# Moving only the used rows of the second expert stage, by a list of row numbers with a bound

**Trace summary.** One profiled execution on the slowest core, in us unless ns is written; L12 is line 12 of the kernel. 1 busy time (PEld: TensorE's weight loads), 2 busy tenths in 40 slices (PEclk: granted clock), 3 DMA queues, 4 the chain that ended last, 5 costly groups with the idle time before them and its releaser, 6 DMA issues. The chain is left out here.

```text
span 4408.0 us, 51781 instructions
## 1 busy us (share of the span) xinstructions
PE 3621.0 (82%) x18146; PEld 2901.7 (66%) x18146; DVE 2642.3 (60%) x3034; ACT 1978.5 (45%) x2427; POOL 788.5 (18%) x679
## 2 busy tenths in 40 slices
PE   5999799478677599995899998885789748999982
PEld 3877566477654488884777776464577637777771
DVE  3264377366556699896444332788433338888875
ACT  2153055344321477774222231573444216777762
POOL 0010300233220022222100000232342011111113
PEclk7999999689887799997999998597899869999996
DMA  5254430544245799997422222242421819999995
GB/s 204 69 206 164 165 121 11 139 126 134 96 150 199 258 387 396 391 397 264 130 79 70 85 73 78 74 146 98 139 68 42 181 56 366 392 392 392 392 345 202
DMA packets 448484, 846.06 MB, mean 192 GB/s; under 512 B 90855, under 2 KB 196519, under 8 KB 442155
## 3 DMA queue, kind: packets, MB, share of 16 engines
q1 hardware_dynamic: 409374, 733.76, 47.4%
q0 software_dynamic: 26704, 92.08, 6.0%
q10 hardware_dynamic: 12224, 17.83, 1.1%
HBM read 702.15 MB, written 136.70 MB: 190 GB/s over the span
## 5 line engine op out<-in xcount | busy, mean ns | idle before, releaser
L1453 DVE TENSOR_TENSOR exp_w_rest<-exp_raw,exp_w_top 128x2048 fp32r<-128x2048 f32 x402 | 912.5, 2289 | 189.2 <-ACT exp_w_top L1359 187.1
L1359 ACT CAST exp_w_top<-exp_raw 128x2048 fp32r<-128x2048 f32 x402 | 768.2, 1916 | 260.8 <-DMA exp_raw<-in_moe_w 107.3
L1260 PE MATMUL exp_up<-exp_w_top,exp_xt_top 128*128 128x512 f32 x1072 | 426.3, 398 | 8.4 <-DVE exp_xt_rest L1458 5.5
L1262 PE MATMUL exp_up<-exp_w_top,exp_xt_rest 128*128 128x512 f32 x1072 | 423.0, 395 | 0.0
L1261 PE MATMUL exp_up<-exp_w_rest,exp_xt_top 128*128 128x512 f32 x1072 | 421.9, 394 | 0.0
L3693 PE MATMUL proj_acc<-proj_h_top,proj_w_top 128*128 128x512 f32 (+1 forms) x848 | 331.5, 391 | 14.0 <-DVE proj_h_rest L3586 8.2
L3695 PE MATMUL proj_acc<-proj_h_top,proj_w_rest 128*128 128x512 f32 (+1 forms) x848 | 320.8, 378 | 0.0
L3694 PE MATMUL proj_acc<-proj_h_rest,proj_w_top 128*128 128x512 f32 (+1 forms) x848 | 320.8, 378 | 0.0
L1260 PEld LDWEIGHTS exp_up<-exp_w_top,exp_xt_top 128*128 128x128 f32 x1072 | 204.5, 191 | 53.0 <-issue 10.5
L1262 PEld LDWEIGHTS exp_up<-exp_w_top,exp_xt_rest 128*128 128x128 f32 x1072 | 203.8, 190 | 44.9
L1261 PEld LDWEIGHTS exp_up<-exp_w_rest,exp_xt_top 128*128 128x128 f32 x1072 | 204.5, 191 | 43.6
(11 more groups left out here) (583 smaller groups left out, 8280.0 us busy)
## 6 DMA issues: line engine op xcount, KB each, us to landing
exp_raw<-in_moe_w SPq DMA_DIRECT2D x210, 1024.0 KB, 13.4
exp_raw<-in_w_gate SPq DMA_DIRECT2D x64, 1024.0 KB, 11.7
exp_raw<-in_w_up SPq DMA_DIRECT2D x64, 1024.0 KB, 10.7
exp_raw<-in_w_down SPq DMA_DIRECT2D x64, 1024.0 KB, 11.4
proj_raw<-in_w_in SPq DMA_DIRECT2D x39, 1024.0 KB, 5.3
proj_raw<-in_w_mod SPq DMA_DIRECT2D x24, 1024.0 KB, 4.9
scratch_rows<-exp_y POOLq DMA_DIRECT2D x35, 512.0 KB
gdn_x<-scratch_g_t SPq DMA_DIRECT2D x16, 768.0 KB, 7.9
```

The lines of the kernel that those rows point to most:

```text
L1260: pe.matmul(out, l_top, w_top[s][:, cs], start=(kk == 0), stop=False)
L1262: last = pe.matmul(out, l_rest, w_top[s][:, cs], start=False, stop=(kk == n_k - 1))
L1359: act.copy(w_top[slot(at, u, Q)][:, :], raw[slot(at, u, R)][:, :]).then_inc(top_done, 1)
L1453: dve.tensor_tensor(w_rest[s][:, :], raw[slot(at, u, R)][:, :], w_top[s][:, :].bitcast(F32), ALU.subtract).then_inc(rest_done, 1)
```

**Timings so far.**

| | before |
|---|---|
| median of 3 runs | 4414.98 us (4413.22 to 4415.23) |
| profiled execution, its own time | 4409.68 us |
| span of the profile | 4408.0 us |
| granted TensorE clock, mean of the span | 0.899 |
| TensorE, VectorE, ScalarE, GpSimd busy | 82%, 60%, 45%, 18% |
| software DMA queue | 26704 packets, 92.08 MB |
| first gather of the second expert stage | at 3632.0 us |
| first and last store of its results | 3691.4 and 4336.5 us |

**Computes.**

```python
def hier_moe(x, w_group, b_group, w_expert, b_expert, w1, w3, w2):
...
    A = T * TOP_K_INNER
    order = jnp.argsort(eid)
...
    padded = (counts + MOE_BLOCK - 1) // MOE_BLOCK * MOE_BLOCK
...
    row_tok = jnp.zeros((n_rows,), jnp.int32).at[dest].set(tok[order])
...
    def expert_block(args):
        xb, e = args
        hid = jax.nn.silu(xb @ w1[e]) * (xb @ w3[e])
        return hid @ w2[e]

    ys = lax.map(expert_block, (xs, blk_exp)).reshape(n_rows, D_)
    out = jax.ops.segment_sum(ys * row_gate[:, None], row_tok, num_segments=T)
```

**Modification.** The table `tok_of` is filled with 2048 (`NO_TOKEN`) in place of 0, and the gathers of the second expert stage get a bound of 1,023, above which a row is left out; `xe` is zeroed once at the start. The numbers of the result rows are made on VectorE: block times 128 plus the partition, from a new constant, plus a large number where the token is 2048 or more. Results go out by an indirect DMA over these numbers with a bound, in place of a plain store of the block. `diff_attention` writes zeros to all 48 blocks of `rows2`, not to the last 16. The first expert stage calls the same function without `extra` and `row_no`.

```diff
--- before.py
+++ after.py
@@ -1023,7 +1023,10 @@
 NT2 = SEQ // P
 
 
-def experts(nc, name, k, blocks, tok_of, x_n, w_gate, w_up, w_down, gates=None, acc=None, rows_out=None, extra=None):
+NO_TOKEN = 2 * SEQ
+
+
+def experts(nc, name, k, blocks, tok_of, x_n, w_gate, w_up, w_down, gates=None, acc=None, rows_out=None, extra=None, row_no=None):
 
 
 
@@ -1065,11 +1068,15 @@
         ht_rest = [ph.sb(f"ht_rest{i}", [P, KF, P], F32R) for i in range(2)]
         y = ph.sb("y", [P, 2, D])
         tab = ph.sb("tab", [1, 64], I32)
+        row_base = ph.sb("row_base", [P, total])
+        unused = ph.sb("unused", [P, total])
+        row_all = ph.sb("row_all", [P, total], U32)
         up_ps = [ph.ps(f"up{i}", [P, 2, BANK]) for i in range(FH)]
         t_hid = ph.ps("t_hid", [P, BANK])
         t_x = ph.ps("t_x", [P, BANK])
         y_ps = ph.ps("y_ps", [P, D])
         tab_in = ph.sem("tab_in")
+        rows_made = ph.sem("rows_made")
         w_in = [ph.sem(f"w_in{i}") for i in range(R)]
         top_done = ph.sem("top_done")
         rest_done = ph.sem("rest_done")
@@ -1092,7 +1099,7 @@
 
         def over_extra(eng, body):
 
-            eng.wait_ge(tab_in, 32)
+            eng.wait_ge(tab_in, 48)
             count = eng.value_load(tab[0:1, 62:63], min_val=0, max_val=more_blocks)
             with eng.Fori(0, more_blocks // 2) as i:
                 for par in range(2):
@@ -1125,6 +1132,8 @@
             def _(sp):
 
                 sp.dma_start(ib_all[:, 0:total], tok_of.rearrange("b p -> p b"), allow_slow_non_contiguous=True).then_inc(idx_in, 16)
+                if row_no is not None:
+                    sp.dma_start(row_base[:, :], row_no).then_inc(tab_in, 16)
                 if gates is not None:
                     sp.dma_start(gb_all[:, :], gates.rearrange("b p -> p b"), allow_slow_non_contiguous=True).then_inc(idx_in, 16)
 
@@ -1171,7 +1180,13 @@
 
             @block.gpsimd
             def _(pool):
+                if extra is not None:
+                    pool.memset(xe[:, :, :], 0.0)
                 pool.wait_ge(idx_in, 32 if gates is not None else 16)
+
+                def skip(n):
+
+                    return {} if extra is None else {"bounds_check": n - 1, "oob_is_err": False}
 
                 def gather(b, par):
 
@@ -1180,7 +1195,7 @@
                     pool.tensor_copy(ib[:, par:par + 1], ib_all[:, bass.ds(b, 1)])
                     pool.drain()
                     pool.indirect_dma_start(out=xe[:, par, :], out_offset=None, in_=x_n,
-                                            in_offset=bass.IndirectOffsetOnAxis(ap=ib[:, par:par + 1], axis=0)).then_inc(xe_in[par], 16)
+                                            in_offset=bass.IndirectOffsetOnAxis(ap=ib[:, par:par + 1], axis=0), **skip(SEQ)).then_inc(xe_in[par], 16)
 
                 def prepare_store(b, par):
 
@@ -1189,6 +1204,9 @@
                         pool.tensor_copy(gb[:, par:par + 1], gb_all[:, bass.ds(b, 1)])
                         pool.drain()
                         pool.sem_inc(gates_done, 1)
+                    if row_no is not None:
+                        pool.tensor_copy(ob[:, par:par + 1], row_all[:, bass.ds(b, 1)])
+                        pool.drain()
 
                 def store(b, par):
                     pool.wait_ge(y_act, b + 3)
@@ -1198,7 +1216,8 @@
                         pool.indirect_dma_start(out=acc, out_offset=bass.IndirectOffsetOnAxis(ap=ob[:, par:par + 1], axis=0),
                                                 in_=y[:, par, :], in_offset=None, compute_op=ALU.add).then_inc(stored, 16)
                     else:
-                        pool.dma_start(rows_out[bass.ds(b * P, P), :], y[:, par, :]).then_inc(stored, 16)
+                        pool.indirect_dma_start(out=rows_out, out_offset=bass.IndirectOffsetOnAxis(ap=ob[:, par:par + 1], axis=0),
+                                                in_=y[:, par, :], in_offset=None, **skip(total * P)).then_inc(stored, 16)
 
                 def end_store(b):
 
@@ -1211,9 +1230,11 @@
                     prepare_store(b, par)
                     store(b - 1, 1 - par)
                 if extra is not None:
-                    pool.memset(ib_all[:, total:total + 1], 0)
+                    pool.memset(ib_all[:, total:total + 1], NO_TOKEN)
                     pool.drain()
                 gather(0, 0)
+                if row_no is not None:
+                    pool.wait_ge(rows_made, 1)
                 prepare_store(0, 0)
                 gather(1, 1)
                 gather(2, 0)
@@ -1446,6 +1467,14 @@
                 dve.sem_inc(xt_done, 1)
                 dve.sem_inc(hid_done, FH)
                 dve.sem_inc(y_dve, 2)
+                if row_no is not None:
+                    dve.wait_ge(idx_in, 16)
+                    dve.wait_ge(tab_in, 48)
+                    dve.tensor_scalar(unused[:, :], ib_all[:, 0:total], float(SEQ), float(2 * total * P), ALU.is_ge, ALU.mult)
+                    dve.drain()
+                    dve.tensor_tensor(row_all[:, :], unused[:, :], row_base[:, :], ALU.add)
+                    dve.drain()
+                    dve.sem_inc(rows_made, 1)
 
                 def rest(at, u):
                     s = slot(at, u, Q)
@@ -4450,7 +4479,7 @@
 
             @block.gpsimd
             def _(pool):
-                pool.memset(zrow[:, :], 0).then_inc(zeroed, 1)
+                pool.memset(zrow[:, :], NO_TOKEN).then_inc(zeroed, 1)
                 for t in range(NT2):
                     pool.wait_ge(sq_done, t + 1)
                     pool.tensor_scalar(stat[:, 1, t:t + 1], stat[:, 0, t:t + 1], 1.0 / D, EPS, ALU.mult, ALU.add).then_inc(ms_done, 1)
@@ -4662,6 +4691,7 @@
         "levels0": np.concatenate(levels, 1), "levels1": np.concatenate([x.T for x in levels], 1),
         "causal": np.where(col <= row, 0.0, NEG), "dist": np.arange(SEQ)[None] - i32[:, None],
         "slopes": np.tile(slopes / ATT_SCALE, (P, 1)), "route_tab": tab,
+        "block_rows": np.arange(N_BLOCKS2)[None] * P + i32[:, None],
     }
     return {n: np.ascontiguousarray(a, dtype=np.float32) for n, a in out.items()}
 
@@ -4726,7 +4756,7 @@
                       (1, a["w_mod_2"][0], a["b_mod_2"][0], s["mod2"], 0)])
         diff_attention(nc, "da", k, s["qk_t"], s["vga"][:, 0:512], [a[n][0] for n in ("lam_q1", "lam_k1", "lam_q2", "lam_k2")],
                        c["rope_cos"], c["rope_sin"], s["o_da"],
-                       [s["images"].rearrange("i (p a) c -> (i p) (a c)", a=2), s["moe1"], s["rows2"][N_EXP2 * P:]])
+                       [s["images"].rearrange("i (p a) c -> (i p) (a c)", a=2), s["moe1"], s["rows2"]])
         delta_rule(nc, "gdn", k, s["g_t"], s["vga"][:, 1024:1040], a["a_log"][0].rearrange("d h -> (d h)"),
                    a["dt_bias"][0].rearrange("d h -> (d h)"), [c["levels0"], c["levels1"]], s["g_rows"],
                    [s["coupled"][i] for i in range(4)], [s["images"][i] for i in range(8)], [s["o_fwd"], s["o_rev"]])
@@ -4750,7 +4780,7 @@
         toks = s["tok_of"].rearrange("(b p) a -> b (p a)", p=P)
         weights = [a[n][0] for n in ("moe_w1_2", "moe_w3_2", "moe_w2_2")]
         experts(nc, "exp2", k, N_EXP2, toks, s["h1_n"], *weights,
-                rows_out=s["rows2"], extra=(EXTRA, s["extra"], s["used"]))
+                rows_out=s["rows2"], extra=(EXTRA, s["extra"], s["used"]), row_no=c["block_rows"])
         finish(nc, "fin2", k, s["h1"], mod("mod2", 5), a["final_g_2"], out, rows=s["rows2"], dest=s["dest"], gates=s["gate2"])
 
 
```

**Outcome.** Run time stayed within half a per cent, down by 0.4%.

The time fell from 4413.22 us to 4392.84 us, medians of five runs each (4408.87 to 4415.23 and 4390.16 to 4394.71). The ratio of the runs is 0.996, with a 95% interval of 0.9948 to 0.9971 (0.9954 by the medians). The profiled execution took 4392.62 us, its span is 4390.4 us, 17.6 us under that of before.

The account below looks back on a forecast made before the run. Transfers were taken to set the second expert stage's pace, with TensorE right behind. Half of TensorE's 24 us, 12 us, plus perhaps 3 us, less 1 or 2, gave 4401 us from 4413, range 4390 to 4413.

Parts of the forecast that it names:

- Main cause: transfers set the pace of the second expert stage, and the change took bytes from them: Second expert stage: 7.34 MB per block at 392 GB/s takes 18.7 us, TensorE right behind; the change removes about 20.4 MB.
- TensorE has some 24 us to give back: Second expert stage: TensorE has only 3.1 to 4.7 us per 100 to give back, some 24 us over 590 us.
- I count half, 12 us: Second expert stage: half of TensorE's 24 us comes, as part of its wait is the order of work on VectorE.
- The bytes alone would be worth 45 us: Second expert stage: some 0.57 MB less per block would alone be worth 1.4 us per block, 45 us in all.
- First gathers and extra blocks, 3 us, less 1 or 2 for the new load: Second expert stage: lighter first gathers and three extra blocks give perhaps 3 us; small load and row arithmetic take 1 or 2.
- Storing by row numbers is free on GpSimd: Second expert stage: the scatter needs about 0.4 us more on GpSimd than the block store, where GpSimd is idle.
- The 32 more blocks of zeros cost nothing in the attention stage: Attention stage: 16.8 MB of added zeros cost nothing, as transfers stand nearly idle, share 0.03, and nothing reads them.
- the forecast's way to a slower end at 4429 us: Zeros, 43 us of transfers, delay attention's loads 14 us; skipped rows still cost queue slots; chance of slower 0.07.

**Why the prediction was right, and where it was not.**

It said 4401 us, from 4390 to 4413, faster with 0.68. The time was 4392.84 us, 20.4 us under the kernel before, where 14 were forecast.

**Main cause: transfers set the pace of the second expert stage, and the change took bytes from them. Right.** Before, a block moved 7.34 MB at 392 GB/s; the change took away about half of the rows' bytes, and the period, the mean time from one block's results to the next over thirty blocks, fell from 18.51 to 17.92 us, 17.9 us in all. Three sides show it. With a third of TensorE's products left out of the kernel before, the period stayed at 18.53 us, so TensorE did not hold it. With the unused rows gathered from distinct tokens in place of token 0, all bytes moved, it stayed at 18.47 us, so it was not the repeated row. With only the gathers leaving rows out, or only the stores, it came to 18.23 and 18.17 us, about half of the gain each.

The Trainium skill's page "HBM Reference", section "Specifications (TRN2)", gives about 358 GB/s as a core's share and says that a core streaming alone gets well above it, about 425 GB/s. The trace agrees in the direction: this one core stood at 392 to 393 GB/s where weights were waited for, above that share and under the 425.

**TensorE has some 24 us to give back: right as a size, but not what held the gain.** With no rows moved but row 0, TensorE was busy 100 of 100 us and thirty periods took 531.55 us, 23.9 us less than before. But with a third of TensorE's products left out of both kernels, so that TensorE has far more to give back, the change still gained only 17.8 us.

**"I count half, 12 us" of those 24: the term that was mis-sized.** It was 17.9 us. The reason given, that part of TensorE's wait came from the order of work on VectorE, was wrong: with no rows moved that wait is gone, at the same order of work, and after the change it is 3.4 us in 500 where it was 19.1. Late weights had passed through ScalarE and VectorE to TensorE; nearly all of that wait was theirs. What kept the last 6 us (23.9 less 17.9) is also not VectorE but the transfers: eight of the thirty blocks still came 0.6 to 0.8 us late. With a third of TensorE's products left out of the kernel after, the period stayed at 17.93 us while ScalarE waited 59.4 us of 500 for weights. That the sum came within 6.4 us of the measured gain is in part luck: a half taken for a reason that fell, and a rate held at 392 GB/s that did not hold.

**The bytes alone would be worth 45 us: not reached even where TensorE allowed it.** The term prices the bytes at 392 GB/s, and the rate fell with them: 385 GB/s with only the gathers leaving rows out, 386 with only the stores, 375 with both (378 in the stretch from 3815 to 3889 us, where weights came late). At 392 GB/s the 6.76 MB of an average block would take 17.2 us, but with a third of TensorE's products left out the kernel after took 17.93 us. Rows left out are not to blame by themselves: with all rows left out by the bound, and with no row transfers at all, that lighter kernel took 16.98 us both times, at VectorE's pace, and the packets of 256 left-out rows took 1.0% of the DMA engines' time. Nor did it help to spread the used rows over all partitions (17.79 us). Used rows are not the same in each block: in the kernel after the row queue moved 2.31 MB from 3815 to 3889 us and 1.33 MB from 3908 to 3980 us. That explains little by this estimate. If each of the first 29 blocks of the lighter kernel took 16.98 us, or the 6.29 MB of its weights and what the row queue moved in its period at 392 GB/s where that is longer, their mean would be 17.4 us, against 17.3 with equal blocks; it was 18.0. Why the rate falls stays open.

**First gathers and extra blocks, 3 us, less 1 or 2 for the new load: mis-sized, they gave nothing.** From the load of the row numbers to the first block's results it took 65.3 us where it took 64.8, and from the 31st block's results to the last stage 103.0 us where it was 102.6. In the extra blocks transfers are not the limit: GpSimd's stores there waited on VectorE's copy of the results, up to 21.9 us before and 17.5 us after.

**Storing by row numbers is free on GpSimd: right, though its size was off.** It takes 2.2 us, 1.6 us more than the store, not 0.4; GpSimd still waits 179 us of 500 for results.

**The 32 more blocks of zeros cost nothing in the attention stage: right, though the queues are not idle there.** The share of 0.03 that the forecast went by is of the window from 640 to 760 us; the zeros go out at 541.0 to 565.6 us, and from 520 to 640 us the share was 0.55 before and is 0.89 after. The attention's score matmuls span 221.8 us both times, so the zeros did not delay that stage's own loads, as the forecast's way to a slower end at 4429 us had it.

**What to carry to other kernels.**

Where transfers set the pace of a stage and another engine is nearly full beside them, taking bytes away gains at most down to that engine's floor; leave the bytes out entirely in one run and the floor is measured, here 23.9 us away. The gain may stop short of it, as the rate can fall with the bytes: here to 375 GB/s from 392, and the gain was 17.9 us. Lighten the other engine before and after the change, and it shows which of the two held the gain. A wait between two compute engines that work in order may be a late transfer handed on, so ask what the first of the chain waited for before it is put down to the order of work. A bound that leaves padding out of a gather or scatter gained here less than half of what its bytes come to at the old rate (0.6 of 1.4 us per block), and each direction brought its half by itself.

**What the runs showed of the hardware.**

- A row left out by the bound still makes a packet under 512 B (3,950 more of them in 500 us), but with no used rows beside them 256 per block took 1.0% of the DMA engines' time and left the period at 16.98 us, the same as with none issued.
- A DMA share of 1.0 does not mean that transfers set the pace: it read 1.00 to 1.03 at 352 to 371 GB/s in the runs without rows, where ScalarE waited for no weights. Waits for weights, and the rate beside that of a stretch that does wait (392 GB/s), told the two apart.
- An indirect scatter of 128 rows, with a bound, kept GpSimd 2.2 us in most blocks and 1.0 us in three; the plain store of the block took 0.57 us.
- Weight pieces beside full row transfers passed at 392 GB/s over 500 us, with one direction of the rows part-filled at 385 to 386, with both at 375 to 379, though weights were waited for in each; why was not found.
